# A fused inference step on Trainium2: the output projection in pairs of tiles with seven half products

## The chip, the cores and the metric

The kernel runs on one core of a Trainium2 chip. It is one program of 52,846 instructions for five engines: TensorE (PE), VectorE (DVE), ScalarE (ACT), GpSimd (POOL) and SyncE (SP), which here only issues DMAs. Each engine works through its own list in order, and semaphores are the only ties between the lists. The metric is the device time of one execution in microseconds (us), median of several runs.

## The reference, cut to what matters

One layer of a diffusion backbone runs over 4096 latent tokens and 256 prompt tokens of 1024 channels. The change touches the last stage alone, which merges four branches of 256 channels each, multiplies by the output weights and adds the result to the input:

```
yA = from_heads(attn_fn(q, k, v)) * jax.nn.silu(gA)
yB = short_conv(bB, cB, hB, conv_l) * jax.nn.silu(gB)
yC = fourier_mix(uC) * jax.nn.silu(gC)
oD, s_f, s_b = gla_mixer(qD, kD, vD, aF, aB, up_f, b_f, up_b, b_b, s0_f, s0_b, gn_l)
yD = oD * jax.nn.silu(gD)
y = jnp.concatenate([yA, yB, yC, yD], axis=-1) @ w_out_l
return x + gate * y, k, v, s_f, s_b
```

`gla_mixer` ends in an RMS norm over the 64 channels of each of four heads, times `gn`. All arithmetic is in float32; the products run as three products of rounded halves (high x high, high x low, low x high).

## The kernel before

The program has five stages one after the other; the attention and scan stage ends with a barrier, and the output stage follows it. There are 34 tiles of 128 tokens, 32 of the latent tokens and 2 of the prompt.

For each tile the output stage does the following. SyncE loads two scan outputs (`od`), three shifted rows for the convolution (`u`), the attention output (`ya`), three sets of gates (`g_ad`, `gbc`) and the Fourier output (`yc`) in `load_mix` and `load_tail`, and the input tile `x`. VectorE in `combine` adds the scan outputs, multiplies the three rows by the taps and sums them, sums the squares that ScalarE's `square` made, and scales by the norm. GpSimd in `join` raises the sums to the power -0.5 and forms the four products with gates, which fill the tile `mix` (128 x 1024). TensorE in `turn` transposes `mix` in eight blocks (L2552). ScalarE rounds the two PSUM banks to `y_hi` (L2518), VectorE takes the remainder as `y_lo` (L2597). TensorE multiplies: `product` makes 8 x 3 products of 128 x 128 by 512 columns for each of the two halves of the output (L271 to L273), 48 for a tile. VectorE scales each half by the gate row out of PSUM (L2627, `gx`), adds `x` (L2630, `y`), and ScalarE's queue stores `y`, which is a tile of its own.

The output weights come in eight pieces of 128 x 2 x 512 and are split into `w_hi` and `w_lo` while the first tile is prepared (L2524, L2605).

The order is written out by hand. All lists run over the tiles in the same order, in double buffers: the transposes of the next tile stand between the two halves of this one, and the combination of the tile after that between the two scalings on VectorE. SyncE waits once in each tile for both halves of the tile before (`added`), loads `x`, then waits for `mixed` and loads the next inputs.

## Time and profile before

| what | us |
|---|---|
| median of three runs | 2574.48 |
| lowest and highest | 2569.6, 2579.91 |
| the profiled execution | 2573.75 |
| its span, first to last instruction | 2572.0 |
| busy: PE, DVE, ACT, POOL | 2393.4, 1381.5, 983.6, 877.3 |
| output stage, 2145 to 2572: PE, DVE, ACT, POOL busy | 403.8, 277.4, 59.2, 182.9 |

The span begins with the first instruction and ends with the last; 1.75 us of the execution lie outside it. The busy time of TensorE counts its products as the profile models them, so it says that the engine had work, not that it ran at its peak. The idle time of an engine matters only where another one waits for what it does.

### The profile page before, as it was taken

Reading aid. Unit: us, or ns where it says so; the run is one execution under the profiler, and the core shown is the slowest. Engines: PE = TensorE matmul, PEld = TensorE weight load, DVE = VectorE, ACT = ScalarE, POOL = GpSimd, SP = SyncE. Lnnn points to the kernel's source line nnn. Section 1 sums busy time; section 2 is a strip of 40 time slices with the busy share of each in tenths; the row PEclk is TensorE's granted clock in tenths of the full one; section 3 lists DMA queues with packets and bytes.
Section 4 is the critical chain, followed back from the end, with each engine's and each line's share of the span. In section 5 each row is a group of like instructions: output and inputs, shape, how many; then the busy total and the mean of one; then the engine's idle time right before and its main releaser. Section 6 shows DMA issues by size and latency. Waiting matters only on the chain. (4 is left out here: it accounts for less than half of the span.)

```text
span 2572.0 us, 52846 instructions
## 1 busy us (share of the span) xinstructions
PE 2393.4 (93%) x18504; PEld 1949.4 (76%) x18504; DVE 1381.5 (54%) x2723; ACT 983.6 (38%) x2047; POOL 877.3 (34%) x1170
## 2 busy tenths in 40 slices
PE   3999999999999969899999968999999995999999
PEld 0788888888888857688888856777777774888887
DVE  2543434343443428555555535667776665666665
ACT  1545454444545433222222224556565552111110
POOL 2233332323233220433333343343333333444443
PEclk8999999999999979999999987999999998999999
DMA  7755555556555443222222248777777786766663
GB/s 285 171 126 116 130 115 129 119 121 130 119 125 116 106 143 99 55 74 74 75 71 70 70 121 171 175 178 169 158 172 164 188 234 223 230 205 219 202 222 131
DMA packets 283981, 373.13 MB, mean 145 GB/s; under 512 B 54789, under 2 KB 213573, under 8 KB 282171
## 3 DMA queue, kind: packets, MB, share of 16 engines
q1 hardware_dynamic: 271468, 349.88, 52.9%
q10 hardware_dynamic: 11775, 20.27, 2.3%
q8 instruction: 97, 1.59, 0.3%
q0 software_dynamic: 592, 0.99, 0.2%
q14 instruction: 49, 0.40, 0.1%
HBM read 249.36 MB, written 121.66 MB: 144 GB/s over the span
## 5 line engine op out<-in xcount | busy, mean ns | idle before, releaser
L271 PE MATMUL p_ps_m<-p_w_hi,p_h_hi 128*128 128x512 f32 x1088 | 435.4, 400 | 7.7 <-DVE p_h_lo L1010 6.3
L272 PE MATMUL p_ps_m<-p_w_lo,p_h_hi 128*128 128x512 f32 x1088 | 426.2, 392 | 0.0
L273 PE MATMUL p_ps_m<-p_w_hi,p_h_lo 128*128 128x512 f32 x1088 | 425.9, 391 | 0.0
L271 PEld LDWEIGHTS p_ps_m<-p_w_hi,p_h_hi 128*128 128x128 f32 x1088 | 205.4, 189 | 49.3 <-issue 6.6
L273 PEld LDWEIGHTS p_ps_m<-p_w_hi,p_h_lo 128*128 128x128 f32 x1088 | 205.5, 189 | 45.3
L272 PEld LDWEIGHTS p_ps_m<-p_w_lo,p_h_hi 128*128 128x128 f32 x1088 | 205.8, 189 | 39.7
L271 PE MATMUL o_ps_y<-o_w_hi,o_y_hi 128*128 128x512 f32 x544 | 215.4, 396 | 5.4 <-DVE o_w_lo L2605 5.4
L272 PE MATMUL o_ps_y<-o_w_lo,o_y_hi 128*128 128x512 f32 x544 | 212.5, 391 | 0.0
L273 PE MATMUL o_ps_y<-o_w_hi,o_y_lo 128*128 128x512 f32 x544 | 212.4, 390 | 0.0
L690 POOL TENSOR_TENSOR p_la<-p_la,p_cum 128x512 f32<-128x512 f32 x34 | 43.7, 1285 | 378.3 <-ACT p_cum L732 374.3
L2348 DVE COPY l_p_t<-a_ps_t 128x512 f32<-128x512 f32 (+1 forms) x136 | 91.5, 672 | 111.0 <-PE a_ps_t L2156 111.0
L2518 ACT ACTIVATE o_y_hi<-o_ps_t 128x512 fp32r<-128x512 f32 x68 | 37.1, 596 | 251.4 <-PE o_ps_t L2552 251.4
L2192 PEld LDWEIGHTS a_ps_o<-a_v_win,l_p_t 128*64 128x64 f32 x2112 | 75.4, 140 | 66.1 <-issue 49.6
L271 PEld LDWEIGHTS o_ps_y<-o_w_hi,o_y_hi 128*128 128x128 f32 x544 | 102.6, 189 | 26.2 <-issue 6.0
L1317 POOL TENSOR_TENSOR p_work<-p_work 128x512 f32<-128x512 f32 x15 | 19.4, 1296 | 295.6 <-DVE p_part_c L1627 295.6
L273 PEld LDWEIGHTS o_ps_y<-o_w_hi,o_y_lo 128*128 128x128 f32 x544 | 102.5, 189 | 21.5
L272 PEld LDWEIGHTS o_ps_y<-o_w_lo,o_y_hi 128*128 128x128 f32 x544 | 102.7, 189 | 20.2
L1001 DVE TENSOR_TENSOR b_xt<-b_xt,p_rb 128x1024 f32<-128x1024 f32 x32 | 39.2, 1225 | 142.8 <-DMA p_rb<-s_rstd 142.8
L2291 DVE TENSOR_REDUCE a_max_c<-a_ps_c 128x1 f32<-128x512 f32 x128 | 87.9, 687 | 48.2 <-PE a_ps_c L2135 46.9
L2002 POOL TENSOR_TENSOR a_kv<-a_s_mid,a_ones 64x256 f32<-64x256 f32 x68 | 49.3, 726 | 188.5 <-DVE a_s_mid L2313 185.7
L2095 ACT ACTIVATE l_p_t<-a_ps_t 128x512 f32<-128x512 f32 x128 | 76.6, 598 | 83.1 <-PE a_ps_t L2164 83.1
L2192 PE MATMUL a_ps_o<-l_cv,l_p_t 128*64 128x64 f32 x2048 | 91.1, 227 | 17.7 <-DMA a_kv<-s_kv 17.5
(398 smaller groups left out, 5949.2 us busy)
## 6 DMA issues: line engine op xcount, KB each, us to landing
a_scan<-s_scan SPq DMA_DIRECT2D x68, 258.0 KB, 6.2
s_scan<-b_w_raw SPq DMA_DIRECT2D x136, 128.0 KB, 2.4
a_kv<-s_kv SPq DMA_DIRECT2D x68, 256.0 KB, 8.4
a_v_win<-s_p SPq DMA_DIRECT2D x132, 128.0 KB
b_xr<-in_x_sample SPq DMA_DIRECT2D x32, 512.0 KB, 6.2
b_xt<-in_x_sample_t SPq DMA_DIRECT2D x32, 512.0 KB, 6.9
o_x<-in_x_sample SPq DMA_DIRECT2D x32, 512.0 KB, 4.7
out_y_sample<-o_y ACTq DMA_DIRECT2D x32, 512.0 KB, 3.7
```

Of the source, the lines that this page charges most:

```text
L271: pe.matmul(out, left_hi(k), right_hi(k), start=(k == 0), stop=False)
L272: pe.matmul(out, left_hi(k), right_lo(k), start=False, stop=False)
L273: last = pe.matmul(out, left_lo(k), right_hi(k), start=False, stop=(k == K8 - 1))
L690: pool.tensor_tensor(la[:, :, :], la[:, :, :], cum[:, :, :], ALU.subtract).then_inc(la_done, 1)
L1001: dve.tensor_tensor(xt[s][:, :, :], xt[s][:, :, :], scale.unsqueeze(1).broadcast_to([P, K8, P]), ALU.mult).then_inc(normed, 1)
L1317: pool.tensor_tensor(part_a, part_a, part_b, ALU.add).then_inc(u4_done, 1)
L2002: pool.tensor_tensor(kv[d][s][here(d), c, W_GRP:], state[here(d), :], ones[here(d), 0:2, :].rearrange("k a b -> k (a b)"), ALU.mult).then_ ...
L2095: act.activation(p_t[h % 2][:, WIN_P:], ps_t[1][:, :], ACT.Copy).then_inc(t1_sb, 1)
L2192: last = pe.matmul(ps_o[z * HD:z * HD + HD, at:at + HD], p_t[p][:, m * P + z * HD:m * P + z * HD + HD], val, start=(n == 0), stop=(n == le ...
L2291: dve.tensor_reduce(max_c[:, p:p + 1], ps_c[p][:, :], AX.X, ALU.max).then_inc(maxc_done, 1)
L2348: dve.tensor_copy(p_t[p][:, 0:cols], ps_t[0][:, 0:cols]).then_inc(t0_sb, 1)
L2518: act.activation(y_hi[s][:, 4 * b:4 * b + 4, :], ps_t[b][:, :, :], ACT.Copy).then_inc(hi_done, 1)
```

## The change

The stage takes tiles in pairs. A pair (256 tokens) times the weights is cut into quarters: A11 and A12 are the two halves of the channels of one tile, A21 and A22 of the other, and seven products of quarters, instead of eight, give the four quarters of the result. The left sides are A11, A12, A22 and four sums (S1 to S4), the right sides two plain quarters of the weights that need no sum, three folded sums in tiles of their own (T1, T2, T4) and two more quarters, one of which is folded in place (T3). Each half product has 4 x 3 products of 512 columns, 12; seven of them 84.

The first two pairs (four tiles) run as before, while the weights are split and then folded: GpSimd forms the folded sums (`fold`, eight of 1024 elements), ScalarE and VectorE split them. The other 15 pairs run in a loop. In it ScalarE copies the transposed quarters out of PSUM (`turn_copy`), GpSimd forms S1 to S4 (`sum_first`, `sum_second`), ScalarE rounds and VectorE splits what the products take (`high`, `low`; `first` and `second` have 1024 elements, `a12`, `a22` and `s4` 512). The products land in six banks; the parts of the result are added by VectorE out of PSUM (`u2`, `u3`, `c11`, `c21`, `c12`) and by GpSimd between SBUF tiles (`u4`, `c22`), and then scaled and added to `x` from SBUF (`scale_and_add`), into `x` itself. `store` sends `x` out, and `load_x` of the next pair waits for `sent`.

Further edits: squares and scalings by head are four small ScalarE operations each, with the sums of squares out of ScalarE's accumulator; gates are loaded straight into `mix`; the norm weight `gn` is multiplied into the rows of the output weights for branch D (`split_piece`); the taps, `gn` and tile 0's loads are made in the stage before; stores go out from SyncE.

The order of SyncE's DMAs late in the program, where the loop is written out. Before, for one tile (`o_gbc`, `o_yc`, `o_g_ad` gates and Fourier rows, `o_x` the input), stores not being in this list:

```order
L2459 DMA o_x<-in_x_sample 128x1024
L2426 DMA o_od<-s_od 128x256 x2
L2428 DMA o_u<-s_conv_u 128x256 x3
L2429 DMA o_ya<-s_ya 128x256
L2430 DMA o_g_ad<-s_p 128x512
L2434 DMA o_gbc<-s_gates_bc 128x512
L2435 DMA o_yc<-s_yc 128x256
```

Now, from the end of one pair into the next (`l_cv` and `o_x` are the two `x` tiles, `q_hi` is `mix` of the tile after next, `l_s_sb` its Fourier rows):

```order
L2489 DMA out_y_sample<-l_cv 128x1024
L2489 DMA out_y_sample<-o_x 128x1024
L2485 DMA o_x<-in_x_sample 128x1024
L2485 DMA l_cv<-in_x_sample 128x1024
L2480 DMA q_hi<-s_p 128x2x256
L2481 DMA q_hi<-s_gates_bc 128x512
L2482 DMA l_s_sb<-s_yc 128x256
```

The two stores have joined this list, ahead of the next pair's loads of `x`, and the gate loads stand behind these.

GpSimd's list for one tile before:

```order
L2475 TENSOR_TENSOR o_mix<-o_ya,o_g_ad 128x256
L2478 TENSOR_TENSOR o_gg<-o_g_ad,o_gn 128x256
L2481 TENSOR_TENSOR o_ve<-o_ss,o_eps 128x4
L2483 TENSOR_TENSOR o_r<-o_ve,o_half_pow 128x4
L2485 TENSOR_TENSOR o_mix<-o_gbc,o_yc 128x256
L2487 TENSOR_TENSOR o_mix<-o_conv,o_gbc 128x256
L2490 TENSOR_TENSOR o_mix<-o_o_n,o_gg 128x256
```

Now the middle of its list for one pair: the gate products of the second tile (`q_hi`), the four sums (`o_turns`), both sums of part results (`l_v_win`, `l_s_sb`), and the rest of the second tile:

```order
L2570 TENSOR_TENSOR q_hi<-l_ya,q_hi 128x256
L2571 TENSOR_TENSOR q_hi<-q_hi,l_s_sb 128x256
L2603 TENSOR_TENSOR o_turns<-o_turns 128x512
L2605 TENSOR_TENSOR o_turns<-o_turns 128x512
L2610 TENSOR_TENSOR o_turns<-o_turns 128x512
L2613 TENSOR_TENSOR o_turns<-o_turns 128x512
L2647 TENSOR_TENSOR l_v_win<-l_v_win,l_s_sb 128x512
L2648 TENSOR_TENSOR l_s_sb<-l_s_sb 128x512
L2575 TENSOR_TENSOR l_v_win<-l_v_win 128x4
L2577 TENSOR_TENSOR l_v_win<-l_v_win 128x4
L2579 TENSOR_TENSOR q_hi<-l_p_t,q_hi 128x256
L2582 TENSOR_TENSOR q_hi<-l_s_sb,q_hi 128x256
```

Six operations on 512 elements have come between the gate products of a tile and its last two products.

The core of the diff (the old code that it takes out is the kernel above; the lists of the first four tiles are cut on ScalarE and VectorE):

```diff
+++ after.py
...
+            def load_tail(t, s, gates=True):
+                tok = t * P
+                if gates:
+                    sp.dma_start(mix[s][:, 0::3, :], io["p1"][bass.ds(tok, P), P1_G:P1_W].rearrange("t (a c) -> t a c", a=2)).then_inc(tail_in[s], 16)
+                sp.dma_start(mix[s][:, 1:3, :], io["gates_bc"][bass.ds(tok, P), :].rearrange("t (a c) -> t a c", a=2)).then_inc(tail_in[s], 16)
+                sp.dma_start(yc[s], io["yc"][bass.ds(tok, P), :]).then_inc(tail_in[s], 16)
+
+            def load_x(t, s):
+                sp.dma_start(x[s], token_rows(io, "x_sample", "x_prompt", t, kind(t))).then_inc(x_in[s], 16)
+
+            def store(t, s, p):
+                sp.wait_ge(added[s], p * 2 + 2)
+                sp.dma_start(token_rows(io, "y_sample", "y_prompt", t, kind(t)), x[s]).then_inc(sent[s], 16)
...
+            for s in range(2):
+                store(2 + s, s, 1)
+            sp.wait_ge(mixed, 4 * PLAIN - 1)
+            load_mix(4 * PLAIN, 0)
+            for p in output_pairs(sp):
+                t = p * 2
+                ahead(sp, t * (P * DM * 4), (t + 1) * (P * DM * 4), *((t + b) * (P * n) for b in (4, 5, 6) for n in (4, 4 * W_GRP, 8 * W_GRP, 4 * P1_W)))
+                for s in range(2):
+                    sp.wait_ge(sent[s], p * 16)
+                    load_x(t + s, s)
+                if more(t + 4):
+                    sp.wait_ge(turned, t * 2 + 6)
+                    load_tail(t + 4, 0)
+                if more(t + 5):
+                    sp.wait_ge(mixed, t + 4)
+                    load_mix(t + 5, 1)
+                    sp.wait_ge(turned, t * 2 + 8)
+                    load_tail(t + 5, 1)
+                if more(t + 6):
+                    sp.wait_ge(mixed, t + 5)
+                    load_mix(t + 6, 0)
+                store(t + 1, 1, p)
+                store(t, 0, p)
+                if isinstance(p, int) and p == PAIRS - 2:
+                    load_gate(1)
...
+            def sum_first(q):
+                pool.wait_ge(copied, q * 4 + 3)
+                pool.tensor_tensor(slot(S3), slot(A11), slot(A21), ALU.subtract).then_inc(s_sum, 1)
+                pool.wait_ge(copied, q * 4 + 4)
+                pool.tensor_tensor(slot(A21), slot(A21), slot(A22), ALU.add).then_inc(s_sum, 1)
+
+            def sum_second(q):
+                pool.wait_ge(s_sum, q * 4 + 2)
+                pool.wait_ge(lo_done, split_at(q, "first"))
+                pool.tensor_tensor(slot(A11), slot(A21), slot(A11), ALU.subtract).then_inc(s_sum, 1)
+                pool.wait_ge(s_sum, q * 4 + 3)
+                pool.wait_ge(lo_done, split_at(q, "a12"))
+                pool.tensor_tensor(slot(A12), slot(A12), slot(A11), ALU.subtract).then_inc(s_sum, 1)
...
+            for p in output_pairs(pool):
+                if more(p * 2 + 3):
+                    join_gates(p * 2 + 3, 1)
+                    join_rest(p * 2 + 3, 1)
+                if more(p * 2 + 4):
+                    join_gates(p * 2 + 4, 0)
+                if not prompt(p):
+                    sum_first(p + 1)
+                    sum_second(p + 1)
+                pool.wait_ge(u3_done, p + 1)
+                pool.wait_ge(p5_kept, p + 1)
+                pool.tensor_tensor(part_2, part_2, part_b, ALU.add).then_inc(u4_done, 1)
+                pool.tensor_tensor(part_b, part_3, part_b, ALU.add).then_inc(c22_done, 1)
+                if more(p * 2 + 4):
+                    join_rest(p * 2 + 4, 0)
...
+            for p in output_pairs(act):
+                a, b = p * 2 + 4, p * 2 + 3
+                act.wait_ge(p1_mm, p + 1)
+                act.wait_ge(added[0], p * 2 - 1)
+                act.activation(part_a, bank_x[:, :], ACT.Copy).then_inc(p1_kept, 1)
+                high(p, "s4")
+                if more(b):
+                    square(b, 1)
+                if not prompt(p):
+                    turn_copy(p + 1, 0)
+                    turn_copy(p + 1, 1)
+                if more(b):
+                    scale(b, 1)
+                if not prompt(p):
+                    turn_copy(p + 1, 2)
+                    turn_copy(p + 1, 3)
+                    high(p + 1, "first")
+                    high(p + 1, "a12")
+                if more(a):
+                    square(a, 0)
+                act.wait_ge(p5_mm, p + 1)
+                act.wait_ge(added[1], p * 2 - 1)
+                act.activation(part_b, bank_x[:, :], ACT.Copy).then_inc(p5_kept, 1)
+                if not prompt(p):
+                    high(p + 1, "second")
+                if more(a):
+                    scale(a, 0)
+                if not prompt(p):
+                    high(p + 1, "a22")
...
+            for p in output_pairs(pe):
+                pe.wait_ge(lo_done, split_at(p, "first"))
+                pe.wait_ge(p5_kept, p)
+                half_product(bank_x, "a11", *weights(0, 0)).then_inc(p1_mm, 1)
+                pe.wait_ge(u3_done, p)
+                half_product(bank_v, "s3", *weights(0, 1)).then_inc(p7_mm, 1)
+                if not prompt(p):
+                    turn(p * 2 + 2, 0, after_copy(p + 1, 0))
+                pe.wait_ge(u2_done, p)
+                pe.wait_ge(lo_done, split_at(p, "second"))
+                half_product(bank_z, "s2", *folded(T2)).then_inc(p6_mm, 1)
+                if not prompt(p):
+                    turn(p * 2 + 3, 1, after_copy(p + 1, 2))
+                pe.wait_ge(c11_done, p)
+                if begin(p):
+                    pe.wait_ge(plain_read, 4 * PLAIN - 2)
+                half_product(bank_y, "a12", *weights(1, 0)).then_inc(p2_mm, 1)
+                pe.wait_ge(p1_kept, p + 1)
+                half_product(bank_x, "s1", *folded(T1)).then_inc(p5_mm, 1)
+                pe.wait_ge(c21_done, p)
+                if begin(p):
+                    pe.wait_ge(plain_read, 4 * PLAIN)
+                pe.wait_ge(lo_done, split_at(p, "a22"))
+                half_product(bank_w, "a22", *folded(T4)).then_inc(p4_mm, 1)
+                pe.wait_ge(c12_done, p)
+                pe.wait_ge(lo_done, split_at(p, "s4"))
+                half_product(bank_q, "s4", *weights(1, 1)).then_inc(p3_mm, 1)
...
+            def scale_and_add(part_of, s, h, n):
+                cols = slice(h * 512, h * 512 + 512)
+                dve.tensor_tensor(part_of, part_of, gate[:, cols], ALU.mult).then_inc(gated, 1)
+                dve.wait_ge(gated, n)
+                dve.tensor_tensor(x[s][:, cols], part_of, x[s][:, cols], ALU.add).then_inc(added[s], 1)
+
+            def low(q, name):
+                at, parts = splits[name]
+                dve.wait_ge(hi_done, split_at(q, name))
+                dve.tensor_tensor(parts[1], at, parts[0], ALU.subtract).then_inc(lo_done, 1)
...
+            for p in output_pairs(dve):
+                a, b = p * 2 + 4, p * 2 + 3
+                if prompt(p):
+                    dve.wait_ge(gate_in, 32)
+                if more(b):
+                    combine(b, 1)
+                low(p, "s4")
+                if more(a):
+                    combine(a, 0)
+                dve.wait_ge(p1_kept, p + 1)
+                dve.wait_ge(p6_mm, p + 1)
+                dve.wait_ge(added[0], p * 2)
+                dve.tensor_tensor(part_2, bank_z[:, :], part_a, ALU.add).then_inc(u2_done, 1)
+                dve.wait_ge(u2_done, p + 1)
+                dve.wait_ge(added[1], p * 2)
+                dve.tensor_tensor(part_3, bank_v[:, :], part_2, ALU.add).then_inc(u3_done, 1)
+                if not prompt(p):
+                    low(p + 1, "first")
+                dve.wait_ge(p2_mm, p + 1)
+                dve.tensor_tensor(part_a, bank_y[:, :], part_a, ALU.add).then_inc(c11_done, 1)
+                dve.wait_ge(c11_done, p + 1)
+                dve.wait_ge(x_in[0], p * 16 + 16)
+                scale_and_add(part_a, 0, 0, p * 4 + 1)
+                if not prompt(p):
+                    low(p + 1, "a12")
+                dve.wait_ge(c22_done, p + 1)
+                dve.wait_ge(x_in[1], p * 16 + 16)
+                scale_and_add(part_b, 1, 1, p * 4 + 2)
+                if not prompt(p):
+                    low(p + 1, "second")
+                dve.wait_ge(p4_mm, p + 1)
+                dve.tensor_tensor(part_3, bank_w[:, :], part_3, ALU.add).then_inc(c21_done, 1)
+                dve.wait_ge(c21_done, p + 1)
+                scale_and_add(part_3, 1, 0, p * 4 + 3)
+                if not prompt(p):
+                    low(p + 1, "a22")
+                dve.wait_ge(p3_mm, p + 1)
+                dve.wait_ge(u4_done, p + 1)
+                dve.tensor_tensor(part_2, bank_q[:, :], part_2, ALU.add).then_inc(c12_done, 1)
+                dve.wait_ge(c12_done, p + 1)
+                scale_and_add(part_2, 0, 1, p * 4 + 4)
```

## Rows read from the trace of the kernel before

**Rows 1.** The page's chain that ended last: shares of the span by engine.
```profile
PE 15%; DMA 1%; POOL 0%; SPq 0%; DVE 0%; issue 0%; ACT 0%; ACTq 0%; DVEq 0%; POOLq 0%
```
**Rows 2.** The same chain in order of time: start us, us, engine, line.
```profile
2219.98 0.87 PE o_ps_t L2552 x8
...
2549.63 0.87 PE o_ps_t L2552 x8
...
2567.61 0.69 DVE o_y L2630
```
**Rows 3.** Busy time by stretches: us, busy us of each engine (instructions), granted clock, DMA share, GB/s.
```profile
2145.00:2163.40 18.40, 1.97 (x8) 1.57 (x8) 10.76 (x12) 5.54 (x8) 8.38 (x11) 0.50 0.61 210
2163.40:2214.50 51.10, 49.52 (x225) 40.77 (x226) 37.54 (x50) 10.35 (x17) 22.79 (x30) 0.96 0.76 262
2214.50:2542.00 327.50, 327.50 (x1561) 273.63 (x1560) 217.49 (x306) 41.77 (x83) 148.26 (x195) 1.00 0.63 209
```
**Rows 4.** VectorE's timeline, 2170 to 2195 us: start, us, engine, line, operation.
```profile
2170.51 1.21 DVE L2605 TENSOR_TENSOR o_w_lo<-l_p_t,o_w_hi 128x1024 fp32r<-128x1024 f32 x1
2171.65 1.21 DVE L2605 TENSOR_TENSOR o_w_lo<-o_stage_w,o_w_hi 128x1024 fp32r<-128x1024 f32 x1
...
2187.39 0.68 DVE L2627 TENSOR_TENSOR o_gx<-o_ps_y,o_gate 128x512 f32<-128x512 f32 x1
2188.11 0.69 DVE L2630 TENSOR_TENSOR o_y<-o_gx,o_x 128x512 f32<-128x512 f32 x1
2188.72 0.42 DVE L2582 TENSOR_TENSOR o_o<-o_od 128x256 f32<-128x256 f32 x1
2189.05 0.95 DVE L2584 TENSOR_TENSOR o_u_w<-o_u,o_taps 128x768 f32<-128x768 f32 x1
...
2190.25 1.02 DVE L2589 TENSOR_REDUCE o_conv<-o_u_w 128x256 f32<-128x768 f32 x1
2191.73 0.96 DVE L2591 TENSOR_TENSOR o_o_n<-o_o,o_r 128x256 f32<-128x256 f32 x1 [0.46 <-POOL o_r L2483]
2192.61 0.68 DVE L2627 TENSOR_TENSOR o_gx<-o_ps_y,o_gate 128x512 f32<-128x512 f32 x1
2193.32 1.20 DVE L2630 TENSOR_TENSOR o_y<-o_gx,o_x 128x512 f32<-128x512 f32 x1
```
**Rows 5.** GpSimd's timeline, 2170 to 2215 us.
```profile
2190.69 1.01 POOL L2483 TENSOR_TENSOR o_r<-o_ve,o_half_pow 128x4 f32<-128x4 f32 x1
2191.66 0.74 POOL L2485 TENSOR_TENSOR o_mix<-o_gbc,o_yc 128x256 f32<-128x256 f32 x1
2192.36 0.92 POOL L2487 TENSOR_TENSOR o_mix<-o_conv,o_gbc 128x256 f32<-128x256 f32 x1
2193.24 0.73 POOL L2490 TENSOR_TENSOR o_mix<-o_o_n,o_gg 128x256 f32<-128x256 f32 x1
2193.94 1.19 POOL L2475 TENSOR_TENSOR o_mix<-l_ya,l_p_t 128x256 f32<-128x256 f32 x1
```
**Rows 6.** Groups of GpSimd (whole span) and ScalarE (output stage): busy us, mean ns, idle before.
```profile
L1293 POOL TENSOR_TENSOR q_lo<-q_lo 128x512 f32<-128x512 f32 x15 | 19.3, 1284 | 0.1
...
L2524 ACT ACTIVATE o_w_hi<-l_cv 128x1024 fp32r<-128x1024 f32 x2 | 2.1, 1040 | 0.0
```
**Rows 7.** SyncE's queue, 2230 to 2254 us.
```profile
2232.80 0.39 SPq L2430 DMA_DIRECT2D l_p_t<-s_p  x1
2233.38 0.34 SPq L2434 DMA_DIRECT2D o_gbc<-s_gates_bc  x1
2233.81 0.38 SPq L2435 DMA_DIRECT2D o_yc<-s_yc  x1
```
**Rows 8.** DMA issues from 2185 us on: count, KB each, median us to landing.
```profile
out_y_sample<-o_y ACTq DMA_DIRECT2D x32, 512.0 KB, 3.7
o_x<-in_x_sample SPq DMA_DIRECT2D x30, 512.0 KB, 4.7
...
o_yc<-s_yc SPq DMA_DIRECT2D x30, 128.0 KB, 4.1
```

More of the change, by code:

```diff
@@ L1711, in attention_scan_stage @@
         cv = late["cv"]
-        v_win = two("v_win", [P, 4, W_GRP])
+        v_win = [late["v_win"][:, :, s, :] for s in range(2)]
         bias = sb("bias", [P, 3, NH, N_WIN])
@@ L2360, in _, with output_pairs, output_stage @@
             join_waves(F_STEPS - 1)
-def output_stage(nc, io, keep, late):
-    PIECES = [(h, m) for h in range(2) for m in range(K8 // 2)]
-    LOADS = 7
+def output_pairs(eng):
+    pairs = N_TOK // P // 2
+    with eng.Fori(2, pairs - 4) as n:
+        yield n
+    for p in range(pairs - 4, pairs):
+        yield p
+def output_stage(nc, io, keep, early, late):
+    K4 = K8 // 2
+    PLAIN = 2
+    PAIRS = N_TOK // P // 2
+    MIX_LOADS, TAIL_LOADS = 5, 3
+    T1, T2, T4 = range(3)
+    SPLITS = ("first", "a12", "second", "a22", "s4")
     with stage(nc) as (ctx, new_sem):
@@ L2530, in _ @@
+            scale(0, 0)
+            split_piece(1)
             square(1, 1)
[L2531 to L2539 removed]
+            split_piece(2)
@@ new lines, in _ @@
+            scale(1, 1)
+            plain_high(0, 0)
+            for n in range(3, 8):
+                split_piece(n)
+            plain_high(1, 1)
+            square(2, 0)
+            scale(2, 0)
+            for which in (T1, T2, T4):
+                fold_high(0, which)
+            square(3, 1)
+            scale(3, 1)
+            plain_high(2, 0)
+            fold_high(1, T1)
+            square(4, 0)
+            scale(4, 0)
+            plain_high(3, 1)
+            square(5, 1)
+            scale(5, 1)
@@ new lines, in _ @@
+            for which in (T2, T4):
+                fold_high(1, which)
+            act.wait_ge(t_lo_done, 6)
+            for n in range(2):
+                turn_copy(PLAIN, n)
+            for m in range(2):
+                fold_last_high(m)
+            for n in range(2, 4):
+                turn_copy(PLAIN, n)
+            act.wait_ge(plain_mm, 6)
+            high(PLAIN, "first")
+            high(PLAIN, "a12")
+            square(6, 0)
+            high(PLAIN, "second")
+            act.wait_ge(plain_mm, 4 * PLAIN)
@@ new lines, in _ @@
+            combine(5, 1)
+            for which in (T2, T4):
+                fold_low(1, which)
+            for h in range(2):
+                plain_rows(2, 0, h)
+            for m in range(2):
+                fold_last_low(m)
+            plain_rows(3, 1, 1)
+            low(PLAIN, "first")
+            low(PLAIN, "a12")
+            combine(6, 0)
+            low(PLAIN, "second")
+            plain_rows(3, 1, 0)
+            low(PLAIN, "a22")
+            for p in output_pairs(dve):
[39 more added lines that the diff above has]
+                scale_and_add(part_2, 0, 1, p * 4 + 4)
```

552 lines of the change are left out of this document (350 added, 202 removed).

## The prediction

> **What bounds the kernel now.** I read the chain that ended last first, then the same chain in order of time, then the busy time by stretches, then VectorE's and GpSimd's own timelines, then SyncE's issues and the landing times of DMAs. The output stage fills the last 427 us of a span of 2572.0 us (the profiled execution took 2573.75 us; the median of the runs is 2574.48 us, so nothing is corrected between them). TensorE has 15 of the 16% of the span that the chain covers [rows 1], which is the output stage, and there it is the same in every tile: the transposes of successive tiles stand at even distance [rows 2], 28 distances in 2549.63 - 2219.98 us, 11.77 us each. Of these 0.87 us are transposes and 10.90 us are 48 products of 512 columns, 0.227 us each. From 2214.5 on TensorE is busy without a gap at the upper clock level, 2.4 GHz (granted 1.00), while VectorE is busy 217 of 327.5 us and GpSimd 148 [rows 3]. So the stage is bound by TensorE, with 66% and 45% on the two engines that are to take more.
>
> **What goes.** A pair of tiles has 96 products now. In the 15 pairs of the new loop it has seven half products of 12, 84: 180 fewer, 180 x 0.227 = 40.9 us. If TensorE stayed the bound, a pair would take 84 x 0.227 + 2 x 0.87 = 20.8 us in place of 23.55.
>
> **What is added, by engine.** VectorE, for one pair, with distances from start to start in its timeline [rows 4]: an operation on 512 elements 0.61 us before an independent one and 0.72 us where the next waits for it, a split of 1024 1.14 us, a combination 0.33 + 0.95 + 1.02 = 2.3 us. New are five splits of sums (two of 1024), five additions from PSUM and eight scalings and additions: 4.1 + 3.4 (at 0.68) + 5.3, with two combinations 17.4 us against 15.6 now (217.49 / 27.8 tiles x 2). GpSimd: eight products of 256 at 0.74 (two fewer than now), two powers at 1.01 [rows 5] and, new, six sums of 512 at 1.28 [rows 6], some 16 us against 10.7 (148.26 / 27.8 x 2). Both would fit into 20.8 us if each ran for itself. They don't: they wait for each other in turn, and the loop has one closed chain through both. Its length sets the pair.
>
> **The port.** VectorE's addition of two SBUF tiles takes 0.69 us alone and 1.20 us where it meets a GpSimd product (2193.32 against 2193.24), the broadcast product 0.96 where a plain one of 256 takes 0.42; GpSimd's next product takes 1.19 for 0.74 [rows 4, 5]. One meeting costs VectorE 0.51 to 0.54 us. The scaling that reads PSUM takes 0.68 us within the same stretch (2192.61) and pays nothing. I take 0.52 for a meeting with 256 elements and, by 1.28 - 0.74 more, about 1.06 with 512 (an estimate from rows 5 and 6). The Trainium skill (SBUF — State Buffer, Who interferes with whom) says that a VectorE operation with two SBUF inputs and a GpSimd operation that reads SBUF exclude each other for the whole instruction. By that, a meeting would cost 0.74 and the time below would be some 15 us longer; the trace shows 0.52, and I go by it.
>
> **The closed chain.** Let E be the end of VectorE's last addition for a pair. From E of one pair to E of the next:
> - SyncE stores that tile from the buffer in which the next x is to land, and waits until it has landed, before it issues anything else: 3.7 us [rows 8], with 0.1 to wake. Now the result has a buffer of its own and the store goes out from ScalarE's queue.
> - Then it issues both x loads and behind them the three gate loads of the tile after next: four distances of 0.5 us (1.01 us for two in [rows 7]), and the last lands 4.1 us later [rows 8]: 6.1 us.
> - GpSimd's two gate products wait for these, and its sums are queued behind them: 1.44 us, and the first sum 1.28 us [rows 5, 6].
> - ScalarE rounds the first 1024 elements, 1.04 us [rows 6]; VectorE splits them, 1.21 us with 0.15 for the second sum that runs on the port [rows 4].
> - VectorE adds C11, scales it, adds x, and splits A12: 0.72 + 0.72 + 0.61 + 0.69, with 0.5 for the third sum on the port: 3.24 us.
> - GpSimd forms the fourth sum and both sums of part results, three of 512, 3.85 us, while VectorE stands waiting for the last of them.
> - VectorE scales and adds, splits 1024, adds C21, scales, adds, splits 512, adds C12, scales, adds: 0.72 + 0.61 + 1.14 + 0.72 + 0.72 + 0.61 + 0.61 + 0.72 + 0.72 + 0.69 = 7.26 us, and four GpSimd products meet it, 4 x 0.52 = 2.1.
> - Six changes of engine at 0.05 us, as between 2191.70 and 2191.73 in [rows 4, 5]: 0.3.
>
> Sum 31.8 us, 8.2 us more than 23.55 and 11 us more than TensorE's own work, which then waits for the second transpose of each pair. ScalarE's small operations (the squares by head, the scalings by head) are hidden under the DMA part of this chain; they come on it only in the first rival. TensorE may come out of its wait at the lower level, 1.2 GHz, as the stretch before the stage's products shows it, granted 0.50 [rows 3]. The four half products behind the wait take 10.9 us, 21.8 at half the clock, and the last of them is read 23 us after the transposes (31.8 less the last 2.1 and the 6.7 of the first rival below), so that costs nothing here.
>
> **The start.** Up to the loop VectorE has 7 combinations (16.1 us), 8 splits of weights and 8 of folded weights (18.2), 8 splits of tiles at 0.65 (5.2), 8 scalings with additions (10.6) and the splits of the first sums (3.5): 53.6 us from 2145, with nothing to wait for at first, since the taps are there. On the port it meets GpSimd's 28 products (14.6), 8 folds of 1024, which no row shows (two of 512 as the upper end, 2 x 1.06 each, 17.0) and 4 sums (4.2); two thirds of its own operations read two SBUF tiles, so 24 of these 35.8 us. With 4 us for the first loads the loop's first pair begins, on VectorE, at about 2226; the bounds are 2215 (TensorE's own four tiles, as now) and 2240 (all meetings paid). The three loads moved into the stage before stand behind stores that wait for other things; I take nothing, at most 1.5 us.
>
> **The sum.** 2226 + 14 pairs x 31.8 = 2671. Counted are the 14 pairs that prepare a next one. The last pair prepares nothing: the gate row and x land at 8.6 us after E (3.8 + 0.1 + 4.7 [rows 8]), then scalings and additions until 15.5 us. The last store takes 3.7 us as now (from 2568.3 to 2572.0, [rows 2]). Span 2690, with the 1.75 us around it 2692 us: 118 us, 4.6%, slower than the profiled execution.
>
> **The rivals.**
> - The gate loads are early enough, and the sums wait for the transposes instead. Then the head of the chain is VectorE's addition 0.42, four squares (0.42 for all of them, as the one square has now, to four times that), 1.3 for GpSimd's power, four scalings, a product 0.74, transposes and a copy of 0.6: 6.7 us where the DMA path has 11.3. A pair takes 27.2 us, the whole 2628. For it: gate loads alone land in 3.7 [rows 8]. Against it: the queue is in order, and they stand behind the store's landing. 18%.
> - The loads land later than in these rows: 1.66 MB issued within 2 us take 6.3 us at the 262 GB/s of the stage's densest stretch [rows 3], 2.5 us more. A pair takes 34.3, the whole 2727. 14%.
> - The two engines meet less on the port: without any of it a pair takes 2.75 us less, 29.0, and the start falls to 2215: the whole 2643. 8%.
> - The other side: TensorE remains the bound, because the chain from the last addition to the next one runs ahead across pairs and none of its links is the one before. This decides if the chain is under 23.5 us, 8 us below my sum: neither the store nor the gate loads nor the sums of GpSimd may be on it. Then a pair takes 20.8 to 23.5 us; at the lower end the time is 2573.75 - 40.9 + 4 for the later start = 2537. For it: TensorE has no gap now, and there is room on both engines. Against it: each link above is a wait that the order of one engine imposes. 3%, and 2% for a chain so near 23.5 that it can't be told from before.
>
> **How the numbers follow.** 55% for 2692 (with the start's bounds and 1 us in a pair 2665 to 2720), the others as given. The range leaves out the other side and the ends of the two DMA cases: 2620 to 2745. A measurement of this kernel tells 0.5% from no change. All cases but the last are slower by over 2%: slower 95%, same 2%, faster 3%.
>
> **What would show it.** The second sum of part results on GpSimd (the last of six operations on 512) stands 31.8 us apart from pair to pair; TensorE has a gap of about 11 us in each, ended by GpSimd's last product ahead of the transposes; GpSimd waits for a DMA (gates or Fourier rows) before its sums in each pair; VectorE waits some 3.9 us for GpSimd in the middle. If GpSimd waits for ScalarE's copies there, the first rival holds. If TensorE's gaps are under 3 us a pair, the forecast is wrong from the ground.

## The result and the profile after

The changed kernel takes 2695.88 us (median of 4 runs, 2693.55 to 2699.04) against 2572.04 us of the kernel before on the same chip: 1.0473 times as long, 95% interval 1.0453 to 1.0494. 2692 was predicted. The profiled execution took 2697.6 us with a span of 2695.7 us.

The page's chain that ended last, shares of the span by engine, where [rows 1] had 15% on TensorE:

```profile
DVE 6%; issue 6%; POOL 5%; ACT 1%; PE 1%; DMA 1%; SPq 0%; POOLq 0%; DVEq 0%; ACTq 0%
```

Busy time by stretches, with columns as in [rows 3]: the time ahead of the first products, the start, and the pairs of the new loop.

```profile
2145.00:2163.40 18.40, 1.97 (x8) 1.57 (x8) 8.67 (x9) 8.41 (x31) 9.38 (x14) 0.50 0.80 286
2163.40:2239.60 76.20, 60.47 (x256) 48.14 (x256) 68.17 (x57) 33.50 (x90) 56.10 (x42) 0.90 0.47 161
2261.00:2674.00 413.00, 308.41 (x1310) 250.91 (x1309) 259.89 (x318) 143.31 (x450) 234.34 (x234) 0.89 0.43 151
```

TensorE, busy without a gap in the third of [rows 3], is idle for 105 of 413 us and was granted 0.89 of its clock in place of 1.00. No other engine is full either: VectorE 63%, GpSimd 57%. That is the picture of a closed chain. It stands in the timelines of one pair, SyncE first, then GpSimd, then VectorE (start us, us, engine, line, operation, and in brackets the idle time before it and what ended it):

```profile
2398.61 0.35 SPq L2489 DMA_DIRECT2D out_y_sample<-o_x  x1
2401.70 0.35 SPq L2485 DMA_DIRECT2D o_x<-in_x_sample  x1
2402.25 0.35 SPq L2485 DMA_DIRECT2D l_cv<-in_x_sample  x1
...
2404.00 0.33 SPq L2482 DMA_DIRECT2D l_s_sb<-s_yc  x1
```

```profile
2409.26 0.74 POOL L2570 TENSOR_TENSOR q_hi<-l_ya,q_hi 128x256 f32<-128x256 f32 x1 [5.42 <-DMA l_s_sb<-s_yc]
...
2410.66 1.29 POOL L2603 TENSOR_TENSOR o_turns<-o_turns 128x512 f32<-128x512 f32 x1
...
2417.69 1.30 POOL L2613 TENSOR_TENSOR o_turns<-o_turns 128x512 f32<-128x512 f32 x1 [1.96 <-DVE k_lo L2955]
...
2420.19 1.29 POOL L2648 TENSOR_TENSOR l_s_sb<-l_s_sb 128x512 f32<-128x512 f32 x1
...
2424.62 0.72 POOL L2582 TENSOR_TENSOR q_hi<-l_s_sb,q_hi 128x256 f32<-128x256 f32 x1
2425.31 1.17 POOL L2570 TENSOR_TENSOR q_lo<-o_ya,q_lo 128x256 f32<-128x256 f32 x1
```

```profile
2397.90 0.69 DVE L2950 TENSOR_TENSOR o_x<-l_v_win,o_x 128x512 f32<-128x512 f32 x1
...
2413.13 1.23 DVE L2955 TENSOR_TENSOR k_lo<-o_turns,k_hi 128x1024 fp32r<-128x1024 f32 x1 [7.55 <-ACT k_hi L2721]
...
2421.51 0.69 DVE L2948 TENSOR_TENSOR l_s_sb<-l_s_sb,o_gate 128x512 f32<-128x512 f32 x1 [3.91 <-POOL l_s_sb L2648]
...
2424.70 1.19 DVE L2948 TENSOR_TENSOR l_s_sb<-l_s_sb,o_gate 128x512 f32<-128x512 f32 x1
2425.93 1.10 DVE L2950 TENSOR_TENSOR l_cv<-l_s_sb,l_cv 128x512 f32<-128x512 f32 x1
...
2429.54 0.69 DVE L2950 TENSOR_TENSOR o_x<-l_v_win,o_x 128x512 f32<-128x512 f32 x1
```

ScalarE's rounding between GpSimd's first sum and VectorE's split, and TensorE's transposes with the gaps ahead of them:

```profile
2412.04 1.58 ACT L2721 ACTIVATE k_hi<-o_turns 128x1024 fp32r<-128x1024 f32 x2 [5.39 <-POOL o_turns L2603]
```

```profile
2393.85 1.09 PE L2807 MATMUL o_ps_t<-ident,q_hi 128*128 128x128 f32 x8 [1.83 <-POOL q_hi L2582]
...
2403.97 1.96 PE L2807 MATMUL o_ps_t<-ident,q_lo 128*128 128x128 f32 x8 [6.25 <-POOL q_lo L2582]
...
2425.49 1.09 PE L2807 MATMUL o_ps_t<-ident,q_hi 128*128 128x128 f32 x8 [2.48 <-POOL q_hi L2582]
```

VectorE's last addition of a pair ends at 2398.59. The store goes out, lands, SyncE sends the x loads (2401.70) and the gate loads (the last at 2404.00), and GpSimd, idle for 5.42 us, starts when that one has landed. Its sums, ScalarE's rounding, VectorE's split and the rest follow in turn until the last addition ends again at 2430.23. The second sum of part results (L2648) gives the length of a pair over many:

```profile
2293.27 1.29 POOL L2648 TENSOR_TENSOR l_s_sb<-l_s_sb 128x512 f32<-128x512 f32 x1
...
2639.30 1.29 POOL L2648 TENSOR_TENSOR l_s_sb<-l_s_sb 128x512 f32<-128x512 f32 x1
2666.43 1.29 POOL L2648 TENSOR_TENSOR l_s_sb<-l_s_sb 128x512 f32<-128x512 f32 x1
```

Eleven distances in 346.03 us: 31.46 us a pair, where 23.55 was before. The last distance is only 27.13, since that pair has no gate loads ahead of it.

### The profile page after: what moved, and what is told of

It is laid out like the page before. It is cut to its first block and busy times, and to the rows that moved or that the text cites. A ratio compares the mean times of both kernels' runs of the same rounds, so it can differ in the third digit from the quotient of the medians.

```text
span 2695.7 us, 52727 instructions
## 1 busy us (share of the span) xinstructions
PE 2394.2 (89%) x18324; PEld 1941.2 (72%) x18324; DVE 1464.7 (54%) x2753; ACT 1119.9 (42%) x2536; POOL 1010.3 (37%) x1234
## 5 line engine op out<-in xcount | busy, mean ns | idle before, releaser
L2200 PEld LDWEIGHTS a_ps_o<-l_v_win,l_p_t 128*64 128x64 f32 x2112 | 75.2, 139 | 64.5 <-issue 47.6
L657 POOL TENSOR_TENSOR b_w_raw<-p_dq,p_decay 128x512 f32<-128x512 f32 x34 | 61.5, 1810 | 125.6 <-ACT p_grow L741 125.6
L2010 POOL TENSOR_TENSOR a_kv<-a_s_at,a_ones 64x256 f32<-64x256 f32 x68 | 49.3, 726 | 156.9 <-DMA a_kv<-s_kv 153.5
L2057 ACT ACTIVATE l_s_sb<-l_s_sb,a_neg_m 128x480 f32<-128x480 f32 x128 | 88.9, 694 | 42.1 <-DVE a_neg_m L2307 41.4
L2200 PE MATMUL a_ps_o<-l_v_win,l_p_t 128*64 128x64 f32 x2112 | 93.3, 230 | 12.8 <-issue 5.2
L1017 DVE SCALAR_TENSOR_TENSOR b_w_raw<-p_dq,p_grow 128x512 f32<-128x512 f32 x34 | 23.5, 692 | 148.2 <-ACT p_grow L741 148.2
L271 PE MATMUL p_bank_b<-p_w_hi,k_hi 128*128 128x512 f32 x255 | 101.5, 398 | 1.0 <-DVE p_w_lo L1584 1.0
L2807 PE MATMUL o_ps_t<-ident,q_lo 128*128 128x128 f32 x136 | 30.1, 394 | 79.7 <-POOL q_lo L2582 77.2
```

The costliest lines, as they stand in the source:

```text
L271: pe.matmul(out, left_hi(k), right_hi(k), start=(k == 0), stop=False)
L657: pool.tensor_tensor(ki[:, :, :], dq[:, 1, :].unsqueeze(1).broadcast_to([P, 2, W_GRP]), decay[:, :, :], ALU.mult).then_inc(ki_done, 1)
L2010: pool.tensor_tensor(kv[d][s][here(d), c, W_GRP:], state[here(d), :], ones[here(d), 0:2, :].rearrange("k a b -> k (a b)"), ALU.mult).then_ ...
L2057: act.activation(s_sb[p][:, 0:N_WIN], s_sb[p][:, 0:N_WIN], ACT.Exp, bias=neg_m[:, p:p + 1], accum_out=sums[:, p, 0:1])
L2200: last = pe.matmul(ps_o[z * HD:z * HD + HD, at:at + HD], p_t[p][:, m * P + z * HD:m * P + z * HD + HD], val, start=(n == 0), stop=(n == le ...
```

## The experiments

All stand against the kernel before in the same session, on the same chip; the sessions are on different chips, so two rows are compared by their ratios, or by the time above the kernel before. "Pair" is the distance of that part sum over eleven pairs, as above (from e7 on it stands on VectorE). Each row starts from the changed kernel and has the edits named.

| run | edits | pair, us | median, us | ratio to before (95%) |
|---|---|---|---|---|
| changed kernel | | 31.46 | 2695.88 | 1.0473 (1.0453 to 1.0494) |
| e1_tail_first | gates ahead of the stores | 27.31 | 2644.42 | 1.0269 (1.0249 to 1.0289) |
| e2_tail_mid | gates between stores and x | 27.17 | 2644.16 | 1.0272 (1.0254 to 1.0289) |
| e3_parts_first | part sums ahead of the fourth sum | 31.97 | 2697.45 | 1.0472 (1.0442 to 1.0501) |
| e4_both | e1 and e3 | 27.22 | 2640.15 | 1.0247 (1.0229 to 1.0266) |
| e5_no_meet | four GpSimd products left out | 30.29 | 2679.28 | 1.0409 (1.0391 to 1.0426) |
| e6_pe_order | e4, TensorE's order | 25.60 | 2617.49 | 1.0168 (1.0151 to 1.0185) |
| e7_parts_vector | e1, TensorE's order, part sums on VectorE | 23.54 | 2589.01 | 1.0050 (1.0035 to 1.0065) |
| e8_orders | e7, the order of all engines | 22.77 | 2580.79 | 1.0020 (1.0007 to 1.0034) |
| e9_start_gate | e8, folds on VectorE, prompt's gate early | 22.61 | 2575.90 | 1.0004 (0.9991 to 1.0018) |
| e10_start_order | e9, the start's order | 22.93 | 2579.16 | 1.0021 (1.0008 to 1.0033) |

**e1_tail_first and e2_tail_mid: are the gate loads on the chain, and what of them?**

```diff
                 if more(t + 6):
                     sp.wait_ge(mixed, t + 5)
                     load_mix(t + 6, 0)
+                    sp.wait_ge(turned, t * 2 + 10)
+                    load_tail(t + 6, 0)
                 store(t + 1, 1, p)
                 store(t, 0, p)
```

In e1 the same load goes from its old place behind the x loads, and the first of them is issued ahead of the loop; in e2 it moves from there to just ahead of them.

> The three gate loads of the even tile are issued one pair earlier in SyncE's order: ahead of both stores, as soon as that slot's transposes are done. Theory (closed chain through store, x loads, gate loads): the gates have landed when GpSimd comes to them, so its first sum starts when ScalarE's third copy of the transposes is there, E + 7.2 us in place of E + 12.1: 4.9 us less in a pair, 26.7 instead of 31.6, and over 14 pairs 69 us: about 2627. Rival (the pair is set by something else, the port or TensorE's lower clock, and GpSimd's wait for the DMA is only where the time shows): under 5 us, 2691 to 2696.

> The same gate loads stand between the stores and the x loads: still behind the store's issue, no longer behind its landing. This tells the store's landing (about 3 us) and the two x issues from the gates' own landing (5.3 us in the changed kernel). Theory: the gates are issued at E + 0.6 to E + 1.6 and land at E + 5.7 (4.1 us, without the 1 MB of x ahead of them) to E + 7.0 (5.4 us, if x wasn't what slowed them); with two gate products the first sum starts at E + 7.2 to E + 8.4: a pair of 26.7 to 27.9 us, 2627 to 2645. Rival (the x loads, which are as late as before, set the pair, not the gates): no change, 2690 to 2696.

Both took 4.2 to 4.3 us off a pair and some 55 us off the whole: the 123.8 us above the kernel before became 68.6 and 68.4. That is 13 pairs' gain, not 14, as the last pair had no gate loads ahead of it anyway. In e2 the store's landing is as in the changed kernel, and the gates still come in time, GpSimd waits 0.46 us. SyncE's queue and GpSimd's timeline of e2:

```profile
2401.14 0.33 SPq L2482 DMA_DIRECT2D l_s_sb<-s_yc  x1
2401.74 0.33 SPq L2485 DMA_DIRECT2D o_x<-in_x_sample  x1
```

```profile
2404.31 0.73 POOL L2570 TENSOR_TENSOR q_hi<-l_ya,q_hi 128x256 f32<-128x256 f32 x1 [0.46 <-DMA l_s_sb<-s_yc]
```

So the last gate load is there 3.2 us after its issue; behind the two x loads (1 MB) it took 5.3 (2404.00 to 2409.26). Of the 7.56 us from the x loads' issue to GpSimd's start some 2 us were x itself, sent just ahead. The rival that nothing changes is out. e1 stayed 0.6 us a pair short of its number, and its VectorE shows why: it now waits for TensorE, which comes out of its gap at the lower of its two levels (1.2 and 2.4 GHz; TensorE's timeline, then VectorE's, of e1; a product of 512 columns starts 0.43 us after the one before it, against 0.227 at the upper level).

```profile
2410.17 1.96 PE L2808 MATMUL o_ps_t<-ident,q_lo 128*128 128x128 f32 x8 [3.69 <-POOL q_lo L2583]
...
2413.21 0.63 PE L2832 MATMUL o_bank_y<-o_w_hi,k_hi 128*128 128x512 f32 x1
2413.63 0.63 PE L2833 MATMUL o_bank_y<-o_w_lo,k_hi 128*128 128x512 f32 x1
```

```profile
2416.59 0.69 DVE L3012 TENSOR_TENSOR l_v_win<-o_bank_y,l_v_win 128x512 f32<-128x512 f32 x1 [0.92 <-PE o_bank_y L2834]
```

**e3_parts_first: does taking VectorE's wait of 3.9 us away shorten the pair?** GpSimd's list becomes first, second, third sum, both part sums, fourth sum.

> GpSimd forms both sums of part results ahead of the fourth sum of halves. Theory: VectorE's wait of 3.9 us for the sum for C22 falls to under 1 us (GpSimd is done with it at E + 19.6 in place of E + 22.9), the fourth sum then meets VectorE once more on the port (0.5 us): 2.7 to 3.2 us less in a pair, 28.4 to 28.9, whole 2651 to 2658. Rival (the wait only moves to another place of the same pair, since the fourth sum, now last, is what the next step needs): under 0.7 us in a pair, 2686 to 2696.

It gained nothing, so the numbers of the theory were wrong, and so was the rival's reason. The wait is gone, and VectorE's operations got slower instead (VectorE, then GpSimd, of e3):

```profile
2419.04 1.67 DVE L2955 TENSOR_TENSOR o_x<-l_v_win,o_x 128x512 f32<-128x512 f32 x1
2420.64 1.77 DVE L2960 TENSOR_TENSOR k_lo<-o_turns,k_hi 128x512 fp32r<-128x512 f32 x1
2422.33 0.68 DVE L2953 TENSOR_TENSOR l_s_sb<-l_s_sb,o_gate 128x512 f32<-128x512 f32 x1
2423.05 1.67 DVE L2955 TENSOR_TENSOR l_cv<-l_s_sb,l_cv 128x512 f32<-128x512 f32 x1
```

```profile
2418.43 1.74 POOL L2650 TENSOR_TENSOR l_v_win<-l_v_win,l_s_sb 128x512 f32<-128x512 f32 x1
2420.11 1.75 POOL L2651 TENSOR_TENSOR l_s_sb<-l_s_sb 128x512 f32<-128x512 f32 x1
```

Three operations take 1.0 to 1.1 us more than 0.69, 3.0 us of the 3.9. The ends tell the mechanism: GpSimd's sum ends at 2420.17 and VectorE's addition, begun 1.1 us before that, ends 0.54 us later at 2420.71; the next sum ends 1.15 us after that, at 2421.86, and VectorE's split 0.55 us later, at 2422.41. Each runs only when the other is done. From the first split to the last addition 1.0 us was left of the gain, and the head of the chain ate it: both stores now went out 0.46 us apart, so x was sent 4.96 us after the second one's issue instead of 3.09 (2.6 to 3.2 over the pairs of the changed kernel, 4.3 to 5.0 here).

**e4_both: what is late next?**

> Gate loads ahead of the stores and sums of part results ahead of the fourth sum, together. If both gains simply add (4.9 and 3.0), a pair takes 23.7 us and the whole is about 2585. Theory: they don't, since a third wait is late next: TensorE forms the fifth half product behind the second transposes, it ends some 8.3 us after they begin, at E + 13.7, ScalarE keeps it until E + 14.3, and both part sums behind it end at E + 16.9; so a pair takes 25.5 us, whole about 2611, and GpSimd's wait ahead of its sums of part results ends with ScalarE's copy of that product.

27.22, not 25.5: the gains do not add, and the third wait is the one named, GpSimd waiting for ScalarE's copy of the fifth product (GpSimd's timeline of e4):

```profile
2420.04 1.29 POOL L2651 TENSOR_TENSOR l_v_win<-l_v_win,l_s_sb 128x512 f32<-128x512 f32 x1 [3.18 <-ACT l_s_sb L2794]
```

It was sized too small: that product ends 14.7 us after VectorE's last addition, not 13.7, by TensorE's lower clock, and the scaling that waits for the sums then met the fourth one (1.76 us).

**e5_no_meet: what do the meetings with GpSimd's small products cost in the changed kernel?**

> The changed kernel without the four GpSimd products that meet VectorE in the last stretch of a pair (the convolution and linear-attention products of the even tile, the attention and Fourier products of the odd tile), from the loop on: the gating of these parts is left out of the output. The two products that stand behind the gate loads stay. Theory (the port is on the chain there, each meeting costs VectorE what is left of GpSimd's instruction: 0.50, 0.41 and 0.54 us in this stretch): 1.45 us less in a pair, 30.1, and 20 us on the whole, 2675. Rival (VectorE's last stretch has slack, so the meetings cost nothing): 2692 to 2698. Rival (these products are on the chain themselves, through the transposes): 4 us or more in a pair, under 2640.

1.17 us in a pair, and the 123.8 us above the kernel before became 104.6, near the 1.45 and 20. VectorE's three operations fall back (VectorE's timeline of e5):

```profile
2416.36 0.69 DVE L2955 TENSOR_TENSOR l_s_sb<-l_s_sb,o_gate 128x512 f32<-128x512 f32 x1
2417.09 0.69 DVE L2957 TENSOR_TENSOR l_cv<-l_s_sb,l_cv 128x512 f32<-128x512 f32 x1
2417.70 0.68 DVE L2962 TENSOR_TENSOR o_a_lo<-o_turns,o_a_hi 128x512 fp32r<-128x512 f32 x1
```

The last stretch, from the scaling at 2413.17 to the end of the last addition at 2420.43, takes 7.26 us where the changed kernel's took 8.72. The port is on the chain, and both rivals are out.

**e6_pe_order.** With p1 to p7 for the seven half products, TensorE's order in a pair was p1, p7, transposes, p6, transposes, p2, p5, p4, p3; it becomes p1, p7, p6, transposes, p2, p5, transposes, p4, p3.

> Gate loads ahead of the stores, part sums ahead of the fourth sum, and TensorE's order changed: the first transposes stand behind the sixth half product, the second ones behind the fifth, so that the products for C11 and C22 run in the gap in which TensorE waited. Theory: with the gates early, what held a pair at 27.3 us was the products behind the second transposes, and these at the lower clock (VectorE waited 0.9 to 1.1 us for C11's product and GpSimd 3.2 us for the copy of the fifth). Both waits go; what is left is combination, squares, powers, products, transposes, sums, splits and additions in turn, with four meetings more on the port, since the part sums of 512 elements now run beside VectorE's additions (1.0 us each): 24.7 to 25.5 us in a pair, 2595 to 2611. Rival (the port takes all of it, as in the run with the part sums alone, which gained nothing): 27 us, 2635 to 2645. Rival (TensorE becomes the bound): 21 us, 2545 to 2555, faster than before the change.

25.60 and 2617, 0.1 us and 6 us above the range: right in kind, slightly short. Both waits named are gone, and the busy time by stretches shows what is full now (columns as in [rows 3]):

```profile
2300.00:2540.00 240.00, 209.76 (x943) 167.14 (x942) 208.54 (x223) 102.77 (x329) 182.99 (x169) 0.97 0.58 197
```

VectorE is busy for 208.5 of 240 us, 22.2 us in a pair, against 17.4 worked out for it alone. The rest is the port: in the pair from 2408.99 on, seven of its operations on two SBUF tiles take 0.4 to 1.1 us longer than alone, 4.9 us together. VectorE still waits there, 2.46 us for ScalarE's rounding of the first sums.

**e7_parts_vector: more work on VectorE, less time?**

```diff
+                dve.wait_ge(u3_done, p + 1)
+                dve.wait_ge(p5_mm, p + 1)
+                dve.tensor_tensor(part_2, bank_x[:, :], part_2, ALU.add).then_inc(u4_done, 1)
+                dve.tensor_tensor(part_b, bank_x[:, :], part_3, ALU.add).then_inc(c22_done, 1)
...
-                pool.tensor_tensor(part_2, part_2, part_b, ALU.add).then_inc(u4_done, 1)
-                pool.tensor_tensor(part_b, part_3, part_b, ALU.add).then_inc(c22_done, 1)
```

> Gate loads ahead of the stores, TensorE's order as in the run before (second transposes behind the fifth half product), and both sums of part results moved from GpSimd to VectorE, where they read the fifth product in PSUM, ahead of the split of the first sums; ScalarE's copy of that product falls away. VectorE, which was busy 22.1 of 25.4 us in a pair, gets two additions more (1.4 us). Theory (GpSimd's sums of 512 elements and VectorE's operations on two SBUF tiles shut each other out; what reads PSUM doesn't take part): three of VectorE's operations fall from 1.66 to 1.78 us back to 0.69 (3.0 us), the fourth sum now meets one of them (up to 1.0 us): 0.6 to 1.6 us less on VectorE in spite of its new work, and no wait for part sums: a pair of 23.3 to 24.8 us, 2587 to 2608. Rival (VectorE is bound by its own work, and the port only shifts it): a pair of 26.9 us, 2637.

23.54 and 2589: two additions more on VectorE, and a pair is 2.1 us shorter than in e6. ScalarE's copy of the fifth product is gone as well, and the fourth sum is back at its old place; what each of these is worth was not taken apart. The additions read PSUM and take 0.69 and 0.68 us; only one operation still meets a sum of 512 (VectorE's timeline of e7):

```profile
2410.01 0.68 DVE L3004 TENSOR_TENSOR l_s_sb<-o_bank_x,l_s_sb 128x512 f32<-128x512 f32 x1
...
2414.72 0.69 DVE L2943 TENSOR_TENSOR o_x<-l_v_win,o_x 128x512 f32<-128x512 f32 x1
2415.33 0.69 DVE L2948 TENSOR_TENSOR k_lo<-o_turns,k_hi 128x512 fp32r<-128x512 f32 x1
2415.93 0.69 DVE L2941 TENSOR_TENSOR l_s_sb<-l_s_sb,o_gate 128x512 f32<-128x512 f32 x1
2416.65 1.66 DVE L2943 TENSOR_TENSOR l_cv<-l_s_sb,l_cv 128x512 f32<-128x512 f32 x1
```

**e8_orders, e9_start_gate, e10_start_order: can the new scheme beat the old one?** e8 changes only the order of statements in the loops; e9 moves the folds (`fold`) from GpSimd's list into VectorE's and gives the prompt's gate row a free buffer; e10 moves two combinations in VectorE's start forward, with ScalarE's and SyncE's lists to match.

> The run with the part sums on VectorE, and the order of all engines changed so that each splits, rounds and transposes what the next pair needs ahead of what only finishes this one: VectorE splits the second half and second sums before it scales C11 and C22, GpSimd finishes the even tile ahead of the fourth sum, TensorE takes the second and first half products, then the transposes; SyncE loads the next rows between the two x loads. Theory: the chain through all engines gets shorter by the scalings and the fourth sum (1 to 2 us), and VectorE with its meetings is near its own work of some 21 us: 22.3 to 23.5 us in a pair, 2573 to 2592, about the time before the change. Rival (the meetings only move to other operations): as the run with the part sums on VectorE, within 6 us of it.

> The run with all orders changed, and two edits outside the loop's pairs: the eight folds of weight rows (1024 elements each) move from GpSimd to VectorE, and the prompt's gate row gets a place of its own and is loaded ahead of the loop, not behind the last stores but two. Theory for the start: GpSimd's folds shut VectorE out there (its splits of 1024 took 3.3 to 3.4 us beside them in place of 1.2; by its timeline some 17 us in all up to 2239.6), as operations of VectorE they cost 8 x 1.15 = 9.2 us: the loop begins about 8 us sooner. For the end: VectorE waited 4.3 us for the gate row, but x lands only some 3 us before that wait's end: 1.5 us. Together 2571, between 2566 and 2576, the same as or just under the time before the change. Rival (VectorE is the bound of the start by its own work, and the folds lengthen it): 2580 to 2590.

> The run before, with the start's order changed: the combinations of the third and fourth tile stand ahead of the folds and of the rows of the first tile on VectorE, their squares and scalings ahead of the rounding of the folds on ScalarE, and SyncE loads the rows of the fifth tile ahead of x for the second. Theory: in the run before, TensorE waited 8.6 us ahead of the third tile's products (2197.18), because the fourth tile's combination stood behind folds and rows until 2191.35 and the third tile's rounding behind that tile's scalings; both move some 8 us forward, and the loop begins 6 to 8 us sooner: 2568 to 2571, 0.2 to 0.3% under the time before the change. Rival (the start is bound by VectorE's sum of work up to the loop, whatever its order): 2574 to 2578.

e8 came as expected: 22.77 us a pair, 0.8 less than before the change, and TensorE busy again for 95% of the time in the loop (columns as above):

```profile
2300.00:2540.00 240.00, 228.94 (x1063) 182.93 (x1062) 220.39 (x274) 112.04 (x359) 167.13 (x169) 1.00 0.65 216
```

e9 cannot be told from the kernel before. Its start gained 3.6 us, not 8: VectorE's last split of the start, at 2238.94 in e8, begins at 2235.37. VectorE is busy 7.6 us less up to the loop (69.2 for 76.8), but idle 4.0 us more: its waits for ScalarE come to 19.1 us for 13.7, up to 4.6 us at a time. e10 missed: it gave the 3.2 us back (2238.58) and came out at 2579, 1 us above its rival's range, and not for the rival's reason. ScalarE's rounding of the last folds stands behind the sixth tile's scalings, and VectorE waits 5.7 us for it where it waited 3.6 (VectorE's timeline of e10):

```profile
2219.55 1.23 DVE L2919 TENSOR_TENSOR o_t_lo<-o_raw,o_t_hi 128x1024 fp32r<-128x1024 f32 x1 [5.72 <-ACT o_t_hi L2679]
```

Behind those scalings stands SyncE's order once more (GpSimd's timelines of e9 and of e10):

```profile
2211.24 1.07 POOL L2575 TENSOR_TENSOR q_lo<-o_ya,q_lo 128x256 f32<-128x256 f32 x1 [1.71 <-DMA l_s_sb<-s_yc]
```

```profile
2214.79 0.74 POOL L2574 TENSOR_TENSOR q_lo<-o_ya,q_lo 128x256 f32<-128x256 f32 x1 [12.30 <-DMA l_s_sb<-s_yc]
```

GpSimd starts on the sixth tile when its last gate load has landed, 3.55 us later than in e9. SyncE issued that load 3.1 us later (2209.57 for 2206.42), because it stands behind the store of the second tile (2203.18 for 2200.05), and VectorE makes that tile's last addition later, behind the combination moved ahead of it. Gate loads ahead of that store weren't tried.

So no version here beats the kernel before. TensorE had finished the first four tiles at 2214.5 [rows 3]; in e9 it begins the loop's products at 2228.40, 13.9 us later. From there to the end of the span e9 takes 345.7 us for 357.5, 11.8 less: the shorter pairs and the early gate row win back a little less than the start loses. What a start without that loss would give wasn't tried.

## Why the prediction was right, point by point

The closed chain, link by link, from the end at 2398.59 to the end at 2430.23:

| link | predicted, us | measured, us |
|---|---|---|
| store issued and landed | 3.8 | 3.1 |
| x and gate loads, issue to landing of the last | 6.1 | 7.6 |
| two gate products | 1.44 | 1.40 |
| first sum | 1.28 | 1.38 |
| ScalarE rounds | 1.04 | 1.09 |
| VectorE splits | 1.36 | 1.15 |
| C11, scale, add, split, change to GpSimd | 3.24 | 3.41 |
| fourth sum, both part sums | 3.85 | 3.82 |
| VectorE to its last addition | 9.36 | 8.72 |
| changes of engine | 0.3 | in the links |
| sum | 31.8 | 31.64 |

That the sums agree to 0.2 us is in part luck: the two DMA links together are 0.8 us longer than predicted (10.7 for 9.9), and the last stretch is 0.6 us shorter.

- **What bounds, and its mechanism: right.** The stores, the in-order loads, GpSimd's wait for the gates, and VectorE's wait for the part sum (3.91 us, 3.9 said) are all there; e1 and e2 showed by taking it away that the DMA part is on the chain.
- **Two DMA terms were mis-sized, against each other.** The store lands in 2.7 to 3.1 us, not 3.7; the gates in 5.3, not 4.1. The second rival had the reason, that the loads are held up by what is sent with them, but not the size: from the x loads' issue on it took 1.5 us more than the 6.1 of the sum, not 2.5.
- **The port: the count was off, and my reading of the rule with it.** Three meetings in the last stretch, not four, 1.45 us for 2.1. The Trainium skill (SBUF — State Buffer, SBUF: two separate sides) calls the shared pair of ports an exclusive lock, which whichever operation starts first gets for the whole instruction, and counts VectorE's operations with two SBUF inputs in, against a GpSimd operation that reads SBUF. The runs bear it out. I had set that aside, since the trace showed 0.52 of 0.74 us. In the changed kernel GpSimd's product ends at 2425.34 and VectorE's scaling 0.55 us later at 2425.89; the next product ends 0.59 us after that, at 2426.48, the next addition 0.55 later, at 2427.03. What a meeting costs is the rest of the instruction that is running: 0.5 us of a product, up to 1.1 of a sum of 512. So 0.52 of 0.74 us was never against the rule; my reading, that a meeting costs the whole 0.74, was wrong.
- **The start: missed by 13.6 us.** The first pair begins on VectorE at 2239.62, at the upper bound, not at 2226. Work and meetings came to the sum named, 77.6 us said, 76.8 busy (8.67 and 68.17 in the rows of the stretches), but not by its parts: in e9, with the folds on VectorE (11.0 us), it is busy 69.2 us, so on GpSimd they had cost it some 18.6 us of meetings (76.8 less 58.2, an estimate) where two thirds of 17.0 were allowed, and the rest came to less. The step that failed is the 4 us for waits: they were 17.8 us, 13.7 of them for ScalarE, which rounds in order behind scalings that wait for GpSimd (4.6, 3.5, 2.1 and twice 1.7 us).
- **The loop and the end: 9.8 us the other way.** From 2239.6 to 2675.0 are 435.4 us for 14 x 31.8 = 445.2: twelve pairs of 31.45, one of 32.3 and the last of 25.7, which has no gate loads ahead of it; I had counted it like the others. The last pair took 16.9 for 15.5, the last store 3.8 for 3.7. Together 2695.7 for 2690: that this is so close is luck, since the start and the pair without gate loads miss in opposite directions.
- **TensorE's gap: half right.** Not one gap of 11 us, but two, 6.25 and 1.8 to 2.5 us, both ended by GpSimd's last product before transposes. That the lower clock costs nothing held for the changed kernel; in e1, with the gates early, VectorE waited 0.9 us a pair for the product behind it.
- **The rivals.** The transposes as the bound (27.2 us a pair, 2628) is what e1 and e2 became, 27.3 and 2644: the next wait in line, named and sized before. In both its head, from VectorE's last addition to GpSimd's first sum, takes 7.2 us for the 6.7 said; most of the 16 us more on the whole are the late start. The other side, TensorE as the bound, needs the chain taken apart in three places, and came near only in e8.

## What to carry to other kernels

When a change takes work from a full engine and gives it to two half-empty ones, add up the chain that goes round through all of them once per step, not their busy shares: 41 us of products fell away here, and a pair went from 23.55 to 31.46 us. Then look for what in that chain stands there only by the order of a list, loads behind a store first: moving them took 4 us off a pair, and with the other changes of order and two moves of work to VectorE the time came back from 1.0473 to 1.0004 of the time before. And put work where the two engines don't shut each other out: with two additions more on VectorE, read from PSUM, a pair took 2 us less.
